# Two transformer blocks on one core: a merged norm chain between them, reordered tiles and splits, and products of constants on TensorE

### What is the reference?

```python
def first_block(x, ...):
    for l in range(DEPTH):
        x = _layer(x, ...)            # pool, window and MoBA mixers, gates, x + merged @ w_out
    return _rmsnorm(x, final_norm_g)  # x * rsqrt(mean(x^2) + 1e-6) * g

def second_block(x, c, ...):
    c_act = jax.nn.silu(c)
    mod = c_act @ ada_w[l] + ada_b[l]
    shift1, scale1, gate1, shift2, scale2, gate2 = ...
    h = rmsnorm(x, norm1_g[l]) * (1.0 + scale1) + shift1
    proj = h @ w_in[l]
    ...                               # forgetting and stick-breaking attention, 8 heads each
    merged = sigmoid(ga) * (o_fox @ w_branch_fox[l]) + sigmoid(gb) * (o_sb @ w_branch_sb[l])
    x = x + gate1 * (merged @ w_out[l])
    h2 = rmsnorm(x, norm2_g[l]) * (1.0 + scale2) + shift2
    x = x + gate2 * hierarchical_moe(h2, ...)   # 16 experts, top 1 group, top 2 experts
    return rmsnorm(x, final_g)
```

### What does the change do?

The square of the first norm's input and the square of that input times the gain are both summed at once, by halves, and the second norm's root is worked out from both sums; the first norm's own output x1 is formed later, after the tiles `va` and `vb`. Branch projections alternate with the transposes of the merged rows. The splits of several weights, and the shares of the modulation, have new places in the list. TensorE multiplies constants at the start, after the first transposes and around `rank`. Cut to its core:

```diff
-PLACED = (FIRST, ROAMING, ("proj", "b"), ("vb",), ("qa",), ...)
+PLACED = (FIRST, ROAMING, ("proj", "b"), ("proj", "f"), ("proj", "s"), ("vb",), ("qa",), ...)
+ADA_HERE = {("va", 1): 1, ("vb", 1): 1, ("qa", 0): 2, ("qa", 1): 2, ("ka", 0): 2, ("ka", 1): 2, ("qb", 1): 2, ("kb", 0): 2,
+            ("kb", 1): 1, ("h0", 0): 2, ("h0", 1): 1, ("h1", 0): 2, ("h1", 1): 2}
...
-        some_ada(dict(cz=1, bz=1, az=1, cq=2, ck=2).get(name, 0))
+        some_ada(dict(cz=1, bz=2, az=2, cq=3, ck=2).get(name, 0))
...
         split_placed(one, (0, 1))
         unit("proj", "a", 0, 0)
-        split_placed(one, (2,), (0,))
+        split_placed(one, (2, 3), (0,))
         unit("proj", "a", 0, 1)
-        split_placed(one, (3,), (1, 2))
+        unit("mT", 1, 0, 0)
+        split_placed(one, (), (1,))
         unit("proj", "a", 1, 0)
-        unit("mT", 1, 0, 0)
         unit("mT", 1, 0, 1)
+        split_placed(va, (0, 1))
+        split_placed(one, (), (2,))
+        unit("proj", "a", 1, 1)
+        unit("mT", 1, 1, 0)
         split_placed(one, (), (3,))
-        split_placed(va, (0, 1))
-        unit("proj", "a", 1, 1)
-        split_placed(two, (0, 1, 2, 3), (0, 1, 2))
+        split_placed(two, (0, 1, 2, 3), (0, 1))
         unit("wout", 1, 0, 0)
-        unit("mT", 1, 1, 0)
+        steps.append(("norm_half", 1, 0))
         unit("mT", 1, 1, 1)
-        steps.append(("norm_half", 1, 0))
-        split_placed(two, (), (3,))
-        split_placed(va, (2, 3), (0, 1))
+        split_placed(two, (), (2, 3))
+        split_placed(va, (2, 3), (0,))
         unit("wout", 1, 0, 1)
 
     steps.append(("mods", 0))
     merge_and_out()
-    steps += [("norm", 1, 0), ("norm", 2, 0)]
+    steps.append(("norm", 1, 0))
+    split_placed(va, (), (1,))
+    steps.append(("norm", 2, 0))
     unit("wout", 1, 1, 0)
-    split_placed(va, (), (2, 3))
     unit("hT", 1, 0, 0)
     unit("hT", 1, 0, 1)
     steps.append(("norm_half", 1, 1))
+    split_placed(va, (), (2, 3))
...
         unit(*u)
-        some_ada(2 if u[0] == "fm" else 1)
+        some_ada(ADA_HERE[u[1:]])
+        if u in (("tm", "va", 1), ("tm", "vb", 1)):
+            steps.append(("x1", int(u[1] == "vb")))
...
-        some_ada(min(len(ada), 2 if u[0] == "fm" else 1))
+        some_ada(ADA_HERE.get(u[1:], 0))
...                                    # splits of proj f and proj s placed among h2, h3, proj f
     unit("proj", "s", 0, 1)
+    unit("mT", 2, 0, 0)
     unit("proj", "s", 1, 0)
-    unit("mT", 2, 0, 0)
+    unit("mT", 2, 0, 1)
     unit("proj", "s", 1, 1)
-    unit("mT", 2, 0, 1)
     unit("mT", 2, 1, 0)
+    split_placed(("wout", 2, 1), (0, 1))
+    unit("wout", 2, 0, 0)
     unit("mT", 2, 1, 1)
-    split_placed(("wout", 2, 1), (0, 1), (0, 1))
-    unit("wout", 2, 0, 0)
-    split_placed(("wout", 2, 1), (2, 3), (2, 3))
+    split_placed(("wout", 2, 1), (2, 3), (0, 1, 2, 3))
...                                    # TensorE
+            def keep_busy(n):
+                for _ in range(n):
+                    nc.tensor.matmul(o_bank, warm[:, 0:P], warm, start=True, stop=True)
+            def keep_busy_late(n, width):
+                for _ in range(n):
+                    nc.tensor.matmul(bank[6][:, 0:width], ones[:, 0:P], con[:, CON["suffix"].start:CON["suffix"].start + width],
+                                     start=True, stop=True, skip_group_check=True)
+            pe.wait_ge(warm_ready, 1)
+            keep_busy(3)
             pe.wait_ge(norm_row_loaded, 32)
...
             last.then_inc(norm_rows_ready, 1)
+            keep_busy(2)
...
+                    if s[1:] == ("rank",):
+                        keep_busy_late(2, 384)
                     unit(n, s[1:], (1,) if begun else (0, 1))
                     n, begun = n + 1, False
+                    if s[1:] in (("hT", 0, 0, 1), ("hT", 0, 1, 0), ("hT", 0, 1, 1)):
+                        keep_busy(1 if s[3:] == (1, 0) else 2)
+                    if s[1:] == ("rank",):
+                        keep_busy_late(2, 384)
...                                    # ScalarE, norm_half and norm
+                if n == 1:
+                    act_e.wait_ge(weighted_ready, 2 * t + 1)
+                    nc.scalar.activation(junk[:, W512:D], xn[:, t, 0:W512], ACT.Square,
+                                         accum_out=stat[:, NORMS.index((2, t)), 6:7]).then_inc(half_sumsq_ready, 1)
...
-                    act_e.wait_ge(x1_ready, 2 * t + 2)
+                    act_e.wait_ge(weighted_ready, 2 * t + 2)
+                    square, eps = xn[:, t, W512:D], s[:, 8:9]
...                                    # VectorE
+            def weighted_half(t, half):
+                cols = slice(half * W512, (half + 1) * W512)
+                dve.wait_ge(*evicted(("wout", 1, t, half)))
+                dve.wait_ge(fin1_loaded, 16)
+                v.tensor_tensor(xn[:, t, cols], x_res[:, t, cols], fin_g[:, cols], ALU.mult).then_inc(weighted_ready, 1)
...
             def norm(n, t):
+                if n == 1:
+                    weighted_half(t, 1)
+                    left_mean(1, t, EPS)
+                    left_mean(2, t, 0.0)
+                    ...
+                    v.tensor_scalar(one[:, 1:2], one[:, 0:1], 1.0 / D, one[:, 8:9], ALU.mult, ALU.add).then_inc(ms_ready, 1)
+                    v.tensor_scalar(two[:, 8:9], one[:, 1:2], EPS, two[:, 8:9], ALU.mult, ALU.add).then_inc(both_biased, 1)
+                elif n == 2:
+                    ...
+                    v.tensor_scalar(two[:, 1:2], two[:, 0:1], 1.0 / D, two[:, 8:9], ALU.mult, ALU.add).then_inc(ms_ready, 1)
+                    link(inverse_root(two))
+                    v.tensor_scalar(xn[:, t, :], xn[:, t, :], two[:, 7:8], None, ALU.mult).then_inc(xn_ready, 1)
+
+            def x1(t):
+                ...
+                link(inverse_root(one))
+                for half in range(2):
+                    cols = slice(half * W512, (half + 1) * W512)
+                    v.scalar_tensor_tensor(x_res[:, t, cols], x_res[:, t, cols], one[:, 7:8], fin_g[:, cols], ALU.mult, ALU.mult)\
+                     .then_inc(x1_ready, 1)
```

More of the change, by code:

```diff
@@ L54 @@
 ROAMING = ("va",)
-PLACED = (FIRST, ROAMING, ("proj", "b"), ("vb",), ("qa",), ("wout", 1, 0), ("wout", 1, 1), ("wout", 2, 1))
+PLACED = (FIRST, ROAMING, ("proj", "b"), ("proj", "f"), ("proj", "s"), ("vb",), ("qa",), ("wout", 1, 0), ("wout", 1, 1), ("wout", 2, 1))
 PIECES = (0, 1, 2, 3)
 ADA_EARLY = 8
+ADA_HERE = {("va", 1): 1, ("vb", 1): 1, ("qa", 0): 2, ("qa", 1): 2, ("ka", 0): 2, ("ka", 1): 2, ("qb", 1): 2, ("kb", 0): 2,
+            ("kb", 1): 1, ("h0", 0): 2, ("h0", 1): 1, ("h1", 0): 2, ("h1", 1): 2}
 ADA_TILES = 4
@@ L188, in plan @@
             low_due = "a"
-        if u in (("fm", "bq", 0), ("fm", "bq", 1), ("bkv",), ("tm", "g4", 1), ("tm", "g5", 1), ("tm", "g2", 1), ("tm", "g3", 1)):
+        if u in (("fm", "bq", 0), ("fm", "bq", 1), ("bkv",), ("tm", "g4", 1), ("tm", "g5", 1), ("tm", "g2", 1), ("tm", "g3", 1), ("tm", "g1", 0)):
             some_ada(2 if u == ("fm", "bq", 0) else 1)
@@ L269, in plan @@
            (("proj", "f", 0, 1), 1), (("proj", "f", 1, 0), 0), (("proj", "f", 1, 1), 0)]
+    f, sb = ("proj", "f"), ("proj", "s")
     for u, n in seq:
+        if u == ("tm", "h3", 1):
+            split_placed(f, (), (0,))
+            steps.append(("y_split_low", "f"))
         unit_and_heads(u, n)
-        some_ada(min(len(ada), 2 if u[0] == "fm" else 1))
+        some_ada(ADA_HERE.get(u[1:], 0))
         if u == ("tm", "h1", 1):
@@ L276, in plan @@
             steps.append(("y_split", "f"))
+            split_placed(f, (0, 1))
         if u == ("tm", "h3", 0):
-            steps.append(("y_split_low", "f"))
+            split_placed(f, (2, 3))
+        if u == ("tm", "h3", 1):
+            split_placed(f, (), (1, 2, 3))
+            split_placed(sb, (0, 1))
+        if u == ("proj", "f", 0, 0):
+            split_placed(sb, (2, 3), (0,))
         if u == ("proj", "f", 0, 1):
             steps.append(("y_split", "s"))
+            split_placed(sb, (), (1,))
         if u == ("proj", "f", 1, 0):
             steps.append(("y_split_low", "s"))
+            split_placed(sb, (), (2, 3))
     assert not todo
@@ L445 @@
 HALF_NORMS = [s[1:] for s in STEPS if s[0] == "norm_half"]
+LEFT_SUMS = [m for n, t in HALF_NORMS for m in ([(1, t), (2, t)] if n == 1 else [(n, t)])]
 XN_NORMS = [s for s in NORMS if s[0] in (0, 2, 3)]
@@ L510, in two_block_kernel @@
         rt_wide = work[:, 2048:2304].rearrange("p (k e) -> p k e", k=KD)
+        warm = work[:, 1024:1536]
         roaming = [work[:, 0:2048], gates[:, 8:16, :].rearrange("p k t -> p (k t)")]
@@ L582, in two_block_kernel @@
         one_row_ready = sem("one_row_ready")
+        warm_ready = sem("warm_ready")
         norm_rows_ready = sem("norm_rows_ready")
@@ L595, in two_block_kernel @@
         half_mean_ready = sem("half_mean_ready")
+        weighted_ready = sem("weighted_ready")
+        both_biased = sem("both_biased")
         ms_ready = sem("ms_ready")
```

(97 more changed lines are left out.)

### What does the profiler show before the change?

How to read it: one execution, slowest core, us unless ns; L and a number is a source line. 1 busy time by engine, 2 the same in 40 slices (tenths; PEclk the granted TensorE clock), 3 DMA queues, 4 the chain that set the end, 5 groups by cost and what they waited for, 6 DMA issues and landing times.

```text
span 718.5 us, 9915 instructions
## 1 busy us (share of the span) xinstructions
PE 681.7 (95%) x3818; PEld 483.8 (67%) x3818; DVE 447.6 (62%) x811; ACT 325.4 (45%) x534; POOL 2.6 (0%) x5
## 2 busy tenths in 40 slices
PE   5999999999999888999999989998999999999894
PEld 3899999777778767999877767775343343343342
DVE  5576967878958778487996788656234323323325
ACT  6544444656685557233568755432123213213214
POOL 1000000000000000000000000000000000000000
PEclk9999999999999999999999999999999999999998
DMA  9977677634736333668746486487999999999961
GB/s 353 417 264 282 219 310 281 234 117 164 294 130 220 131 117 119 234 257 329 314 162 228 144 325 234 176 320 325 384 427 417 429 431 423 422 426 426 419 264 59
DMA packets 20011, 201.65 MB, mean 281 GB/s; under 512 B 2434, under 2 KB 3458, under 8 KB 7556
## 3 DMA queue, kind: packets, MB, share of 16 engines
q1 hardware_dynamic: 19248, 200.08, 70.4%
q10 hardware_dynamic: 724, 1.04, 0.4%
HBM read 200.07 MB, written 1.05 MB: 280 GB/s over the span
## 4 chain that ended last, share of the span: by engine, by line
PE 73%; DVE 13%; ACT 6%; DMA 4%; issue 3%; ACTq 0%; DVEq 0%
PE psum L887 14%; PE psum L1226 13%; PE psum L888 13%; PE psum L889 13%; PE psum L1274 7%; DVE ring_rounded L1811 5%; PE psum L1191 3%; DMA ring<-in_expert_w_down 3%; PE psum L1171 2%; DVE ring L1617 2%; PE psum L1089 1%; DVE gates L1742 1%; PE psum L1109 1%; PE psum L1127 1%; ACT ring_rounded L1457 1%
## 5 line engine op out<-in xcount | busy, mean ns | idle before, releaser
L1811 DVE TENSOR_TENSOR ring_rounded<-ring,ring_rounded 128x1024 fp32r<-128x1024 f32 (+1 forms) x131 | 154.3, 1212 | 32.6 <-ACT ring_rounded L1457 32.6
L1457 ACT ACTIVATE ring_rounded<-ring 128x1024 fp32r<-128x1024 f32 (+1 forms) x132 | 130.4, 1038 | 12.0 <-PE psum L889 10.3
L887 PE MATMUL psum<-hT_rounded,ring_rounded 128*128 128x256 f32 x360 | 102.5, 285 | 0.5 <-ACT foxT L1388 0.5
L889 PE MATMUL psum<-hT_rounded,ring_rounded 128*128 128x256 f32 x360 | 101.9, 283 | 0.0
L888 PE MATMUL psum<-work_rounded,ring_rounded 128*128 128x256 f32 x360 | 101.9, 283 | 0.0
L888 PE MATMUL psum<-ring_rounded,hT_rounded 128*128 128x512 f32 (+1 forms) x224 | 87.0, 388 | 0.0
L887 PE MATMUL psum<-ring_rounded,hT_rounded 128*128 128x512 f32 (+1 forms) x208 | 83.7, 403 | 0.1
L1226 PE MATMUL psum<-ring,work 128*64 128x512 f32 x320 | 83.8, 592 | 0.0
L889 PE MATMUL psum<-ring_rounded,work_rounded 128*128 128x512 f32 (+1 forms) x208 | 80.5, 387 | 0.0
L887 PEld LDWEIGHTS psum<-hT_rounded,ring_rounded 128*128 128x128 f32 x360 | 69.1, 192 | 1.1 <-ACT foxT L1388 0.6
L888 PEld LDWEIGHTS psum<-work_rounded,ring_rounded 128*128 128x128 f32 x360 | 69.1, 192 | 0.1
(11 more groups left out here) (289 smaller groups left out, 1047.2 us busy)
## 6 DMA issues: line engine op xcount, KB each, us to landing
ring<-in_chunks SPq DMA_DIRECT2D x44, 2048.0 KB, 8.2
ring<-in_expert_w_down SPq DMA_DIRECT2D x16, 2048.0 KB, 16.3
ring<-in_expert_w_gate SPq DMA_DIRECT2D x12, 2048.0 KB, 15.1
ring<-in_expert_w_up SPq DMA_DIRECT2D x8, 2048.0 KB, 18.0
gates<-in_expert_w_up SPq DMA_DIRECT2D x8, 1024.0 KB, 20.9
hT<-in_expert_w_gate SPq DMA_DIRECT2D x4, 1024.0 KB, 15.6
mixed<-in_expert_w_gate SPq DMA_DIRECT2D x4, 1024.0 KB, 17.7
ring<-in_chunks SPq DMA_DIRECT2D x4, 512.0 KB, 7.5
```

Source lines behind the costliest of these rows:

```text
L887: nc.tensor.matmul(out, a[0], b[0], start=start, stop=False, skip_group_check=True)
L889: return nc.tensor.matmul(out, a[1], b[0], start=False, stop=stop, skip_group_check=True)
L1457: nc.scalar.activation(as_rounded(high_piece(c, q)), src[:, piece_of(c, q)], ACT.Copy).then_inc(chunk_hi, 1)
L1811: v.tensor_tensor(as_rounded(w[:, piece]), w[:, piece], was_rounded(high_piece(c, q)), ALU.subtract)\
```

### How long did it take before?

| what | value |
|---|---|
| median of three executions | 719.61 us (716.91 to 720.57) |
| the profiled execution, its own time | 720.32 us |
| its span | 718.5 us |
| TensorE matmul busy | 681.7 us (95%) |
| VectorE busy / ScalarE busy | 447.6 us (62%) / 325.4 us (45%) |
| shares of the chain that ended last | PE 73%, DVE 13%, ACT 6%, DMA 4%, issue 3% |
| read from memory | 200.07 MB |
| 230 to 240 us: PE busy, DVE busy, granted clock | 8.09, 9.86 us, 0.95 |
| 240 to 250 us: PE busy, granted clock | 10.00 us, 0.88 |
| 400 to 420 us: PE busy, DVE busy | 17.15, 16.95 us |
| 420 to 430 us: PE busy, granted clock | 10.00 us, 0.83 |
| 450 to 460 us: PE busy, granted clock | 8.26 us, 0.83 |
| 480 to 490 us: PE busy | 6.74 us |
| 490 to 500 us: PE busy, granted clock | 9.76 us, 0.83 |
| PE waits for the splits' eviction L1747, in total | 1.9 us |
| PE waits for expert down weights, in total | 2.0 us |

### Did it help?

New time over old: 0.9897, so faster.

The kernel after the change takes 711.14 us (median of four, 710.51 to 711.99) against 719.6 us (median of four): the ratio is 0.9897, 95% interval 0.9878 to 0.9916. So it is faster by 1.0%, 7.4 us by the ratio (the two medians differ by 8.5 us), inside the predicted range but half of the 15 us that were forecast.

What follows compares the result with a forecast made beforehand. Up to the router TensorE was taken to bound the kernel wherever inputs are ready, losing time to gaps and the slower clock after them. Terms summed to 20 us, 15 us was taken: 704.5 us, between 698 and 712.

Steps and rivals of the forecast that it cites:

- The norm chain: Before the transposes of the second block's input: chain about 2.5 us shorter per tile, both gaps close, 8 us gained.
- The merge of the first block: In the merge, 1.9 us idle then clock 0.88; VectorE stays busy and keeps its work, so 2 us of 3.5 gained.
- The second block's heads: In the second block's last heads, VectorE has about five modulation products of 1.15 us less: 3.5 us gained.
- The last projections: In the last projections, a 1.7 us wait followed by clock 0.83: 2.5 us gained.
- Products of constants: At the start, constants put the next matmuls at full clock, 2 us gained; around the rank another 2 us.
- What would be lost on the way: Modulation products loading VectorE in the first block and the experts' weight stream: most gain passes, 15 us taken of 20.

### Why the predicted gain of 15 us became 7.4 us

The direction was right. The gain was put at twice its size, because the largest term, that both waits before the transposes of the second block's input close, held for the first token tile only. The main cause of the measured gain is the new order of tiles, transposes, splits and modulation products: with the old norm chains put back the kernel still took 712.73 us, ratio 0.9914 to the kernel before, while the whole change gives 711.14 us and 0.9897, and without the products of constants it took 712.13 us. Of that order, the part in the last projections gave 3.0 us as the only change to the kernel before; the rest was not tried alone. That the time lies inside the predicted range is partly luck: 5 us had been taken off for a loss that did not come.

- **The norm chain (8 us forecast; the step that failed).** The prediction said the chain becomes 2.5 us shorter for each tile, just the time that TensorE waits, so that 4.7 us of waiting and 3.4 us of slow clock go. The first tile's chain became as short as was said: 4.9 us (251.9 to 256.8 us) from the last eviction to the normalised rows, instead of 7.4 us (255.6 to 263.0 us). Its two ends in the kernel before (start, us, what), then in the kernel after (start, us, line; idle time in brackets):

```profile
255.61 0.69 DVE x_res L1752
...
262.22 0.76 DVE gates L1684
```

```profile
251.92 0.69 DVE L1846 TENSOR_TENSOR x_res<-psum,x_res 128x512 f32<-128x512 f32 x1 [0.92 <-PE psum L913]
...
256.02 0.75 DVE L1746 TENSOR_SCALAR gates<-gates,stat 128x1024 f32<-128x1024 f32 x1
```

  The second tile's took 6.4 us instead of 7.4 us and started late, so the wait there rose from 2.1 to 3.5 us, with the granted clock at 0.70 and 0.62 in the two 5 us stretches from 270 us. Over both tiles TensorE waited 4.7 us before and 3.5 us after, and lost 3.4 us to the clock in both (after: 5 x 0.30 + 5 x 0.38). So 1.2 us of the 8 us came, and a new wait of 1.59 us on a low split just ahead took as much back. The reason for the second tile's wait stands in ScalarE's timeline of the kernel after (start, us, line; idle time in brackets):

```profile
260.55 0.67 ACT L1359 ACTIVATE attn<-x_res 128x512 f32<-128x512 f32 x1
...
264.12 0.64 ACT L1364 ACTIVATE attn<-gates 128x512 f32<-128x512 f32 x1 [2.81 <-DVE gates L1709]
264.66 0.19 ACT L1364 ACTIVATION_READ_ACCUMULATOR attn<-gates 128x1 f32 x1
264.75 3.89 ACT L1517 ACTIVATE ring_rounded<-ring 128x1024 fp32r<-128x1024 f32 x4
268.55 0.62 ACT L1382 ACTIVATE attn<-x_res 128x512 f32<-128x512 f32 x1
```

  and in VectorE's of the same kernel (L1709 is the weighting, L1905 a low split, L1846 the eviction, L1746 the normalised rows):

```profile
263.40 0.68 DVE L1709 TENSOR_TENSOR gates<-x_res,sig 128x512 f32<-128x512 f32 x1
264.01 2.35 DVE L1905 TENSOR_TENSOR ring_rounded<-ring,gates_rounded 128x1024 fp32r<-128x1024 f32 x2
266.28 0.68 DVE L1846 TENSOR_TENSOR x_res<-psum,x_res 128x512 f32<-128x512 f32 x1
...
271.88 0.75 DVE L1746 TENSOR_SCALAR gates<-gates,stat 128x1024 f32<-128x1024 f32 x1
```

  ScalarE's new square of the weighted half (L1364) needs a product that VectorE makes only after the first tile's transposes are evicted. ScalarE stands 2.81 us before it, and four splits of 3.89 us come behind it, so the squares that end the chain start at 268.55 us. VectorE at the same time does two low splits (2.35 us) ahead of the eviction that starts the chain. The Trainium skill, "PSUM — Partial Sum Buffer", section "Engine vs sequencer instructions", says that these engines' queues are strictly first in, first out; the rows agree, as the splits, whose data were there, did not pass the waiting square. With the four splits ahead of the square the kernel took 708.87 us and the wait 2.0 us; with the two low splits moved too, 706.34 us and 0.6 us, 4.8 us less than the change as made. The prediction compared the chain's length with the wait and did not ask what stands in the list in front of each link.

- **The merge of the first block (2 us forecast).** Under-sized. With the old norm chains in the new order the first transposes came 4.4 us earlier than before, 0.8 us of it from the start of the kernel, so about 3.6 us. VectorE is as full as before (9.86 of 10 us), but TensorE has transposes and products alternating and is busy 10.00 of 10 us at clock 1.00 from 230 to 240 us, where it had 8.09. A new wait of 1.59 us on a low split came behind it, 0.86 us with the old norm chains; that it comes from the place of the first tile's squares is read from the trace and wasn't tried alone.

- **The second block's heads (3.5 us forecast).** Nothing: from the forget sums to the last suffix product it is 96.3 us before and 96.2 us after. The old wait of 2.8 us with its slow clock (1.7 us) went, and 3.5 us of idle time came in four waits, the longest 1.96 us on the low splits of the forgetting projection, which the change had put behind the attention steps of the last pairs of heads; about 1 us of the difference isn't accounted for. The kernel after was lucky here: behind the 1.96 us its clock stayed at 1.00, and in the traces of four other kernels with the same heads and the same wait the clock fell and the stretch took 97.1 to 97.4 us. With these splits alone moved forward the kernel took 708.11 us, 3.0 us less than the change as made. "About five" modulation products fewer was also wrong: VectorE has 8 instead of 10 over the whole of the heads.

- **The last projections (2.5 us forecast).** Right in kind and a little small: from the last suffix product of the heads to the first transpose for the router the whole change is 4.8 us shorter in the traces, and this part as the only change to the kernel before gave 3.0 us.

- **Products of constants (4 us forecast at start and rank).** Over-sized. Without them the kernel took 712.13 us, 1.0 us more, with intervals that overlap. At the start they bring full clock but delay the first real product by 1.0 us (15.44 instead of 14.43 us); at the rank the gathers end in a wait of 1.94 us for ScalarE. Even the 0.9 us at the start (first product of the pool mixer at 89.5 instead of 90.4 us) doesn't always come: in the trace of the kernel with only the four high splits moved, which has all the constants, that product began at 90.5 us, and the first group of constants took 3.41 us instead of 2.88 us.

- **What would be lost on the way (5 us taken off).** Nothing was: 9.8 us at the first expert product and 9.8 us at the end of the span, with the wait on the down weights 2.0 us before and 2.1 us after. The modulation products moved to the first block cost no wait of TensorE: from 30 to 240 us it is busy throughout.

The forecast terms come to 20 us, the two traces differ by 9.8 us. The largest of what is missing is in the second tile's gap and the heads: the splits moved there gave back 4.8 and 3.0 us one by one; both at once wasn't tried.

### What carries over to other kernels?

Where every engine works through a fixed list, a shorter chain pays only if each of its links also stands in the right place of its engine's list: for every link, ask what independent work is ahead of it and whether that work waits on something that the change has just added. When one half of a chain moves to another engine, move the independent work of both engines to the waiting side of the new link. Before adding constants to keep TensorE's clock up, ask whether they delay the next real product and whether its result is what the rest waits for: here these two things left 1.0 us of the 4 us.

### What did the runs show of the hardware?

The price of an idle gap of TensorE isn't fixed by its length. Before the second tile's transposes the kernel before and the one with only the last projections reordered run the same instructions with the same 2.1 us gap. The first of the fences is the kernel before, the second the other (stretch, length; busy us of TensorE, its weight loads, VectorE, ScalarE and GpSimdE; granted clock, DMA share, GB/s).

```profile
275.00:280.00 5.00, 2.88 (x18) 2.26 (x17) 4.40 (x9) 2.72 (x7) 0.00 (x0) 1.00 0.57 241
```

```profile
275.00:280.00 5.00, 2.88 (x17) 2.26 (x17) 4.40 (x9) 2.56 (x7) 0.00 (x0) 1.00 0.61 261
280.00:285.00 5.00, 5.00 (x23) 4.11 (x23) 4.97 (x10) 5.00 (x11) 0.00 (x0) 1.00 0.00 0
```

The first has a clock of 0.66 from 280 to 285 us behind the gap, the second 1.00: 1.7 us (5 x 0.34) in one execution and nothing in the other. The same 3.5 us gap had 0.70 and 0.62 (3.4 us) in the kernel after and 0.81 and 0.85 (1.7 us) in the one without constants. The same 1.96 us wait in the heads cost no clock in the kernel after, and 1.7 us in each of four others, in the 5 us stretches at and behind it: 0.87 and 0.79 with the old norm chains, 0.66 without constants, 0.89 and 0.77 with the four high splits moved, 0.69 and 0.97 with the two low splits moved too. The two levels themselves are plain: in the kernel after a product of 512 columns takes 0.43 us at 1.2 GHz (from 274.71 us on) and 0.23 us at 2.4 GHz (from 279.20 us on). The Trainium skill, "TensorE: Matmul & The Clock Gate", section "What's actually happening", says that the activity is watched on a rhythm that runs freely of the kernel; that would explain it, and these runs show only that the cost varies. So a gap of 2 us is worth somewhere between its idle time and 1.7 us more, and a single pair of traces can differ by that much: the spans before and with the last projections reordered differ by 4.8 us and the times by 3.0 us, and 1.5 us of the 4.8 us are there at the forget sums, ahead of anything that was reordered.
